# Running sums of the state space decays brought by broadcast transfers, and a second pair of banks for the gate projection

### Which function is being tuned?

```python
la = jnp.transpose((dt * a).reshape(bsz, nc, l, g, e), (0, 1, 3, 4, 2))
cum = jnp.cumsum(la, axis=-1)
...
seg = cum[..., :, None] - cum[..., None, :]
decay = jnp.exp(jnp.where(causal, seg, -jnp.inf))
cb = jnp.einsum("bclgn,bcsgn->bcgls", cc, bc)
y_diag = jnp.einsum("bcgels,bcsgep->bclgep", cb[:, :, :, None] * decay, xd)
...
y = y.reshape(bsz, s, SSM_D_INNER) * jax.nn.silu(z)
```

### Which lines change?

The running sums `cum` are turned once on TensorE, copied by VectorE, and written to a small tensor in memory. SyncE then loads them, eight heads at a time, into all 128 partitions of a buffer of the weight ring, once for each step, in a new order of the ring. ScalarE's Relu reads that buffer instead of the banks 6 and 7. The matmuls of L633 are gone. The gate projection takes the banks 5 and 0 for even groups and 6 and 7 for odd groups.

```diff
+NZ = NG * KD * GW // UW
+RAW_ORDER = [("z", z) for z in range(6)]
+for step in range(NG * NT):
+    RAW_ORDER += [("decay", step)]
+    RAW_ORDER += [("z", z) for z in (range(6, 10) if step == 0 else range(2 * step + 8, min(2 * step + 10, NZ)))]
+    RAW_ORDER += [("wo", u) for u in range(2 * (step - 4), 2 * (step - 3)) if u >= 0]
+RAW_ORDER += [("wo", u) for u in range(8, MX)]
+RAW_AT = {u: NM + n for n, u in enumerate(RAW_ORDER)}
+R_FFN = NM + len(RAW_ORDER)
...
-        Z_BANKS = (5, 0)
+        Z_BANKS = ((5, 0), (6, 7))
...
+            if n < R_FFN:
+                kind, k = RAW_ORDER[n - NM]
+                if kind == "decay":
+                    return relu_done, 2 * k + 2
+                return lo_done, (S_Z if kind == "z" else S_WO) + k - S_Z + 1
...
+                    if u == 0:
+                        sp.wait_ge(cum_out, 16)
+                    h = (u % NT) * NH + u // NT * HG
+                    load(RAW_AT["decay", u], cum_rows[h:h + HG, :].rearrange("h l -> (h l)").partition_broadcast(P))
...
+            pool.wait_ge(cumT_ready, 1)
+            g.dma_start(cum_rows, dt_T[0:NT * NH, 0:P]).then_inc(cum_out, 16)
...
+                if m == 11:
+
+                    pe.wait_ge(cum_ready, 1)
+                    tr(ps[0:NT * NH, 5, 2 * NT * NH:2 * NT * NH + P], cum[:], ident[:]).then_inc(cumT_mm, 1)
...
+                elif half == 0 and g == 1:
+                    pe.wait_ge(cb_done, 1)
                 elif half == 0:
-                    pe.wait_ge(z_done, NT * g)
+                    pe.wait_ge(z_done, NT * (g - 1))
...
-                for b in range(2):
-                    if u >= 1:
-                        pe.wait_ge(relu_done, 2 * u + b - 1)
-                    elif b == 0:
-                        pe.wait_ge(cb_done, 1)
-                    for j in range(4):
-                        h = t * NH + g * HG + b * 4 + j
-                        last = mm(ps[:, 6 + b, j * P:(j + 1) * P], la[:, h:h + 1].broadcast_to([P, P]), tri[:],
-                                  start=True, stop=True)
-                    last.then_inc(bc_mm, 1)
...
                 for b in range(2):
-                    act.wait_ge(bc_mm, 2 * u + b + 1)
+                    if b == 0:
+                        act.wait_ge(*full(RAW_AT["decay", u]))
                     if u >= 1:
                         act.wait_ge(mix_done, 2 * u + b - 1)
                     for j in range(4):
                         h = t * NH + g * HG + b * 4 + j
-                        last = A(decay[:, b, j, :], ps[:, 6 + b, j * P:(j + 1) * P], ACT.Relu,
+                        c = (b * 4 + j) * P
+                        last = A(decay[:, b, j, :], unit(RAW_AT["decay", u])[:, c:c + P], ACT.Relu,
                                  bias=cum[:, h:h + 1], scale=-1.0)
...
+                if m == 12:
+                    dve.wait_ge(cumT_mm, 1)
+                    V.tensor_copy(dt_T[0:NT * NH, 0:P], ps[0:NT * NH, 5, 2 * NT * NH:2 * NT * NH + P]).then_inc(cumT_ready, 1)
 
             dve.wait_ge(cb_mm, 1)
+            dve.wait_ge(cum_out, 16)
```

More of the change, by code:

```diff
@@ L60 @@
 assert ITEM % NRAW == 0 and ITEM % NPART == 0
-R_Z = NM
-R_WO = R_Z + NG * KD * GW // UW
-R_FFN = R_WO + MX
+NZ = NG * KD * GW // UW
[7 more added lines that the diff above has]
+R_FFN = NM + len(RAW_ORDER)
 R_KVQ = R_FFN + ITEM
@@ L248, in build_kernel @@
         pool_step, = sems("pool_step")
+        (cumT_mm, cumT_ready, cum_out) = sems("cumT_mm cumT_ready cum_out")
+        cum_rows = nc.dram_tensor("cum_rows", (NT * NH, P), F32).ap()
         (btr_mm, b_done, cb_mm, cb_done) = sems("btr_mm b_done cb_mm cb_done")
-        (xs_tr, x_done, bc_mm, relu_done, dec_done, mix_done) = sems(
-            "xs_tr x_done bc_mm relu_done dec_done mix_done")
+        (xs_tr, x_done, relu_done, dec_done, mix_done) = sems(
+            "xs_tr x_done relu_done dec_done mix_done")
         (st_mm, st_done, yd_mm, yoff_mm, y_done, sq_done, yn_done, yt_mm, yt_hi, yt_done) = sems(
@@ L290, in freed @@
         def freed(n):
-            if n < R_Z:
+            if n < NM:
                 return lo_first, n + 1
+            if n < R_FFN:
[3 more added lines that the diff above has]
+                return lo_done, (S_Z if kind == "z" else S_WO) + k - S_Z + 1
             if n < R_KVB:
-                return lo_done, n - R_Z + 1
+                return lo_done, n - R_FFN + S_FFN - S_Z + 1
             if n < R_QB:
@@ L347, in _ @@
                     gain_bias(0)
[L348 to L351, removed]
+            for kind, u in RAW_ORDER:
+                if kind == "z":
+                    load(RAW_AT["z", u], d["w_z"][u])
+                elif kind == "wo":
+                    load(RAW_AT["wo", u], d["w_out"][u])
+                else:
+                    if u == 0:
+                        sp.wait_ge(cum_out, 16)
+                    h = (u % NT) * NH + u // NT * HG
+                    load(RAW_AT["decay", u], cum_rows[h:h + HG, :].rearrange("h l -> (h l)").partition_broadcast(P))
             for c in range(NC):
@@ L590, in z_step @@
                 if u == 0:
-                    pe.wait_ge(cum_ready, 1)
+                    pe.wait_ge(cumT_ready, 1)
                     pe.wait_ge(conv_done, NM - 3)
+                elif half == 0 and g == 1:
+                    pe.wait_ge(cb_done, 1)
                 elif half == 0:
-                    pe.wait_ge(z_done, NT * g)
+                    pe.wait_ge(z_done, NT * (g - 1))
                 for j in (2 * half, 2 * half + 1):
@@ L599, in z_step @@
                         for t in range(NT):
-                            last = three(ps[:, Z_BANKS[t], :], rows_of(k, tok(t)), part(q, k % 2 * GW, (k % 2 + 1) * GW),
+                            last = three(ps[:, Z_BANKS[g % 2][t], :], rows_of(k, tok(t)), part(q, k % 2 * GW, (k % 2 + 1) * GW),
                                          k == 0, k == KD - 1)
@@ L664, in mixer_output @@
                     if t:
-                        pe.wait_ge(relu_done, 2 * NU)
+                        pe.wait_ge(cb_done, 1)
                 if t == 0:
@@ L1062, in z_silu @@
                     act.wait_ge(parts_used, S_Z + 4 * (g + 1))
-                A(z_gate[:, t, g, :], ps[:, Z_BANKS[t], :], ACT.Silu).then_inc(z_done, 1)
+                A(z_gate[:, t, g, :], ps[:, Z_BANKS[g % 2][t], :], ACT.Silu).then_inc(z_done, 1)
             def head_decays(u):
@@ L1101, in _ @@
             for z in range(NPART, NPART + 4):
-                high(R_Z + z, S_Z + z)
+                high(RAW_AT["z", z], S_Z + z)
             z_silu(0)
@@ L1122, in _ @@
                     for r in (2 * (u - NU + 5), 2 * (u - NU + 5) + 1):
-                        high(R_WO + r, S_WO + r)
+                        high(RAW_AT["wo", r], S_WO + r)
             y_channel_major(NU - 1)
@@ L1131, in h_high @@
                       ps[:, LN_BANKS[ln][t][b], :].rearrange("p (k c) -> p k c", k=4), ACT.Copy).then_inc(h_hi_done, 1)
-            for r in range(NPART, MX + NPART):
-                high(R_WO + r, S_WO + r)
+            for r in range(NPART, MX):
+                high(RAW_AT["wo", r], S_WO + r)
+            for r in range(NPART):
+                high(R_FFN + r, S_FFN + r)
             for t in range(NT):
@@ L1452, in _ @@
             for z in (NPART, NPART + 1):
-                low(R_Z + z, S_Z + z)
+                low(RAW_AT["z", z], S_Z + z)
             for u in range(NU):
@@ L1478, in _ @@
                 if u >= NU - 5:
-                    low(R_WO + u - NU + 5, S_WO + u - NU + 5)
+                    low(RAW_AT["wo", u - NU + 5], S_WO + u - NU + 5)
                 dve.wait_ge(pow_ok, u + 1)
@@ L1511, in _ @@
             dve.wait_ge(x_in, 16)
-            for r in range(5, MX + 2):
-                low(R_WO + r, S_WO + r)
+            for r in range(5, MX):
+                low(RAW_AT["wo", r], S_WO + r)
+            low(R_FFN, S_FFN)
+            low(R_FFN + 1, S_FFN + 1)
             def h_low(t, ln):
```

### What did one profiled run look like?

How to read it: one execution, slowest core, us unless ns; L and a number is a source line. 1 busy time by engine, 2 the same in 40 slices (tenths; PEclk the granted TensorE clock), 3 DMA queues, 4 the chain that set the end, 5 groups by cost and what they waited for, 6 DMA issues and landing times.

```text
span 1363.4 us, 19869 instructions
## 1 busy us (share of the span) xinstructions
PE 1301.5 (95%) x6182; PEld 1052.1 (77%) x6182; DVE 1062.5 (78%) x1419; ACT 906.5 (66%) x1268; POOL 61.5 (5%) x94
## 2 busy tenths in 40 slices
PE   7999988999998899699999999999999999999996
PEld 7988867788887765478888888888888888888884
DVE  6975775655556243699899999999999998998998
ACT  5666853444442343187888878878878888888784
POOL 4000110000000000200000000000000000000000
PEclk9999999999999899799999999999999999999998
DMA  9642225565544231599999999999999999999992
GB/s 354 227 155 94 94 75 188 165 217 182 183 157 128 80 138 48 201 343 381 353 383 383 323 410 384 342 399 376 346 407 367 349 403 352 377 376 338 408 398 99
DMA packets 103726, 374.23 MB, mean 274 GB/s; under 512 B 12032, under 2 KB 12288, under 8 KB 103040
## 3 DMA queue, kind: packets, MB, share of 16 engines
q1 hardware_dynamic: 100512, 362.11, 71.3%
q0 software_dynamic: 3168, 11.54, 3.2%
HBM read 365.74 MB, written 7.86 MB: 274 GB/s over the span
## 4 chain that ended last, share of the span: by engine, by line
PE 87%; DVE 6%; ACT 3%; issue 2%; DMA 1%; POOL 1%; POOLq 0%; SPq 0%; ACTq 0%; DVEq 0%
PE ps L529 26%; PE ps L531 25%; PE ps L530 25%; PE ps L521 3%; PE ps L897 2%; PE ps L958 2%; DVE w_lo L1334 1%; ACT w_hi L1017 1%; ACT work L1074 1%; PE ps L865 1%; DMA raw<-w_xbc_dram 1%; PE ps L927 1%; POOL pow_out_t L460 0%; DVE bn L1495 0%; DVE h_lo L1519 0%
## 5 line engine op out<-in xcount | busy, mean ns | idle before, releaser
L1750 DVE TENSOR_TENSOR w_lo<-raw,w_hi 128x1024 fp32r<-128x1024 f32 x528 | 635.2, 1223 | 58.8 <-ACT w_hi L1264 46.2
L1264 ACT ACTIVATE w_hi<-raw 128x1024 fp32r<-128x1024 f32 x528 | 555.8, 1060 | 101.6 <-PE ps L531 97.6
L529 PE MATMUL ps<-w_hi,h_hi 128*128 128x512 f32 (+1 forms) x976 | 391.2, 401 | 8.2 <-DVE h_lo L1519 4.8
L531 PE MATMUL ps<-w_hi,h_lo 128*128 128x512 f32 (+1 forms) x976 | 381.0, 390 | 0.0
L530 PE MATMUL ps<-w_lo,h_hi 128*128 128x512 f32 (+1 forms) x976 | 379.4, 389 | 0.0
L529 PEld LDWEIGHTS ps<-w_hi,h_hi 128*128 128x128 f32 x976 | 183.7, 188 | 43.9 <-DVE h_lo L1519 4.2
L531 PEld LDWEIGHTS ps<-w_hi,h_lo 128*128 128x128 f32 x976 | 183.6, 188 | 39.7
L530 PEld LDWEIGHTS ps<-w_lo,h_hi 128*128 128x128 f32 x976 | 184.2, 189 | 35.1
L529 PE MATMUL ps<-w_hi,hid_hi 128*128 128x512 f32 x440 | 176.2, 400 | 3.2 <-DVE hid_lo L1544 1.5
L1017 ACT ACTIVATE w_hi<-raw 128x1024 fp32r<-128x1024 f32 (+1 forms) x134 | 138.1, 1044 | 61.5 <-PE ps L531 54.7
L530 PE MATMUL ps<-w_lo,hid_hi 128*128 128x512 f32 x440 | 174.7, 397 | 0.0
(11 more groups left out here) (288 smaller groups left out, 1199.8 us busy)
## 6 DMA issues: line engine op xcount, KB each, us to landing
raw<-w_moe_gu_dram SPq DMA_DIRECT2D x356, 512.0 KB, 5.6
raw<-w_moe_dn_dram SPq DMA_DIRECT2D x176, 512.0 KB, 5.8
raw<-w_ffn_gu_dram SPq DMA_DIRECT2D x44, 512.0 KB, 4.4
raw<-w_xbc_dram SPq DMA_DIRECT2D x24, 512.0 KB, 9.8
raw<-w_ffn_dn_dram SPq DMA_DIRECT2D x22, 512.0 KB, 4.6
raw<-w_z_dram SPq DMA_DIRECT2D x16, 512.0 KB, 4.3
raw<-w_out_dram SPq DMA_DIRECT2D x16, 512.0 KB, 3.4
ln_gb<-ln_gb_dram SPq DMA_DIRECT2D x4, 1024.0 KB, 8.0
```

Of the source, the lines that this page charges most:

```text
L529: mm(outp, a[0], b[0], start=first, stop=False)
L531: return mm(outp, a[1], b[0], start=False, stop=last)
L1264: A(w_hi[:, (S_MOE + r) % NPART, :], unit(R_MOE + r), ACT.Copy).then_inc(hi_done, 1)
L1750: TT(w_lo[:, (S_MOE + r) % NPART, :], unit(R_MOE + r), w_hi[:, (S_MOE + r) % NPART, :].bitcast(F32), ALU.subtract)\
```

### How fast was the old version?

| what | value |
| --- | --- |
| median time | 1360.99 us |
| the profiled execution's own time | 1365.18 us |
| its span | 1363.4 us |
| mean granted TensorE clock | 0.985 |
| TensorE busy | 1301.5 us (95%) |
| VectorE busy | 1062.5 us (78%) |
| ScalarE busy | 906.5 us (66%) |

### Did it help?

New time over old: 0.994, so faster.

The kernel after takes 1354.21 us as the median of 8 runs (1352.78 to 1357.76), the kernel before 1360.99 us (8 runs, 1360.27 to 1365.3). The ratio is 0.994, with a 95% interval of 0.9925 to 0.9956: about 0.6% faster, 6.8 us by the medians. The median lies inside the range that was given, with the right sign. The kernel before falls into two groups of times in every set of runs, about 1359 to 1362 us and 1363 to 1367 us, and its profiled execution (1365.18 us) is of the upper one, so the two traces differ by more than the medians do. What made it faster is another matter, and most of this document is about that.

The account below looks back on a forecast made before the run. The prediction took TensorE to set the pace in the state space section, with ScalarE next. Of 15.5 us saved there, 4.8 us from middle steps and some 6 us from outer ones made about 10.5 us: 1350.5 us, range 1344 to 1357.

Parts of the forecast that it names:

- The sum: State space section, TensorE alone: removed matmuls and ended Silu waits give 15.5 us, of which about 10.5 us reach the end.
- Four outer steps: Outer four of eight state space steps: nearly the full 1.7 us or more each, some 6 us with the 1.38 us wait.
- the wait of 1.38 us: Gate projection on TensorE: its longer wait for Silu, which the second pair of banks removes, counted with the outer steps.
- 13.7 us to the removed matmuls: State space section: sixteen matmuls of L633 a step take 1.71 us on TensorE, 13.7 us over eight steps, all removed.
- 1.8 us to the second pair of banks: Gate projection: the second pair removes its waits for Silu, 1.38 and 0.42 us.
- TensorE setting the pace: State space section, about 95 to 197 us: TensorE sets the pace, busy 10.3 us of an 11.3 us step.
- Not all of it reaches the end: State space section: of TensorE's 15.5 us only about 10.5 us shorten the kernel, as engines wait for each other.
- ScalarE as the next limit: State space steps: without L633 TensorE needs 8.5 us a step, so ScalarE, busy 9.5 us, becomes the limit.
- the four middle steps: Middle four of eight state space steps: about 10.1 us each instead of 11.3, which gives back 4.8 us.
- Nothing lost or gained behind the section: After the state space section: the gain of about 10.5 us carries to the kernel's end unchanged.
- The way to the other side: Weight ring: late decay rows or lost room delay splits 2 us a step, 16 us against 10.5: 1366 us; slower 0.08.

### Why was the prediction right in its time and wrong in its cause?

The main cause of the measured gain is the second pair of banks for the gate projection. With the same amount of matmuls at the same place, one pair took 1.0024 of the kernel before and two pairs 0.9945. Removing the matmuls is by itself worth nothing measurable: with two pairs the kernel took 0.9945 with their time put back on TensorE, where nobody reads them, and 0.994 without; with one pair 1.0034 with and 1.0026 without. The second pair is worth about 11 us by these ratios (0.9945 against 1.0024), more than the whole gain of 6.8 us, since the rest of the change costs time: with the transfers, one pair and the matmuls at their old place the kernel took 1.0034, some 4.6 us more than before. The change of source for the decays still has its part, as it frees the second pair.

- Forecast: 1350.5 us, 1344 to 1357. Measured: 1354.2 us, a gain of 6.8 us where 10.5 were forecast. The sign and the range held. That is in part luck: the largest credit was given to the wrong part, the second pair was taken at a sixth of its worth, and what the rest of the change costs was left out. The sum does not add up either. Four outer steps of 1.7 us are 6.8 us and with the wait of 1.38 us 8.2 us, where the prediction has 6 us, and 6 and 4.8 us are 10.8 us and not 10.5 us; by its own terms it would have forecast 13.0 us, 1348.0 us.
- The sum credited 13.7 us to the removed matmuls and 1.8 us to the second pair of banks. This is the step that failed, in both terms. The 1.8 us were the waits for Silu as the trace before showed them, 1.38 and 0.42 us. But the matmuls stood in the same stretch ahead of the gate matmuls and covered the rest of that wait: with one pair and no matmuls it was 7.3 us (3.9 and 3.4 us). A wait that is short because other work covers it says nothing of what it costs once that work is removed. With the matmuls held at a later place, taking one pair instead of two made the section 11.3 us longer, 6.6 us by the two waits and up to 5.4 us by the clock.
- The prediction began with TensorE setting the pace in this section. It was busy 97.5 of 104.7 us in the section before, so 7.2 us were waits already. With two pairs and the matmuls' time put back, waits were 1.6 us and the clock 1.00: there TensorE does set the pace, and taking its work away moves the limit at once to VectorE. The waits rose by 7.9 us.
- "Not all of it reaches the end" was right. Its reason named ScalarE as the next limit; with two pairs of banks that is wrong, as all of the 9.5 us of TensorE's waits in the section of the kernel after end with VectorE. With one pair and no matmuls ScalarE does hold TensorE up, by the 7.3 us of its Silu. Taking away VectorE's wait for GpSimd shortened the section from 97.1 to 92.1 us, though the time over the kernel fell by only 2 us, within overlapping intervals.
- The split over the steps failed too. The forecast was 4.8 us from the four middle steps (10.1 us each) and 6 us from the four outer ones. Measured at the products with the mixing matrices, the first two steps gained 8.3 us on the kernel before; steps 2 to 4 took 10.2 us each, close to the forecast, but step 5 took 13.1 us, which leaves 1.2 us for the four middle ones; the last two lost 1.8 us.
- The clock was in no term of the sum. TensorE with less work and more waits was granted 0.93 in the section instead of 0.98, 6.8 us lost instead of 2.1. It shows where the lead, the time by which the same work comes sooner than in the kernel before, shrank from 11.1 us at step 4 to 7.6 us at the section's end: the gate matmuls of step 5 took 1.6 us more than at full clock, and the stretch between the last two sets of transposes back took 10.46 us (177.72 to 188.18) against 8.93 before (186.90 to 195.83), 1.5 us more at the lower clock.
- "Nothing lost or gained behind the section" held nearly: the lead was 7.6 us at the end of the section and 7.1 us at the first SwiGLU transposes after it (250.06 against 257.12), and the medians differ by 6.8 us. The two traces end 9.4 us apart (1354.0 against 1363.4 us); the clock differs between them in later work that the change leaves alone (0.95 against 0.93 over 200 us), and single runs of the kernel before differ by up to 5 us in one set (1360.27 to 1365.3).
- The way to the other side that the prediction named, decay rows that come late or take the room of weights, at 16 us, did not occur. Without the transfers the ratio was 0.9935 against 0.994, and the trace after has no wait of ScalarE for them. The transfers matter in another way: they free the banks 6 and 7, without which there is no second pair.

What stays open: the matmuls at their old place could not be combined with two pairs of banks, since both need the banks 6 and 7, so the two parts were crossed with the matmuls at a later place. With one pair and the matmuls at their old place the transfers made the kernel 0.34% slower than before. ScalarE was busy 75.3 us in that section instead of 73.0, and its Relu over the transferred rows is slower (below), 2.1 us over eight steps; that this is the reason is argued, not shown. Since the matmuls were put back at a place where TensorE waits anyway, what they would cost with two pairs at another place is not shown either.

### What carries over to other kernels?

When a change removes work from the busiest engine, ask which waits that work covered, and what the wait would be without it: the wait in the trace is only the part that sticks out. Work and a wait can fill the same time, so that removing the work alone gains nothing, while removing the wait gains even with the work still there; when a change does both, cross them before crediting one. The quickest test of whether removed work mattered is to put it back where nobody reads it: here 14.7 us of matmuls came back at no measurable cost. A free buffer may be worth more than the work whose removal freed it.

### What did the runs show of the hardware that was not expected?

- With two pairs of banks, a section of nearly the same length ran at a granted clock of 1.00 with the matmuls put back and at 0.93 without them. Idle pieces of 0.5 to 2.2 us, none longer, came ahead of the stretches at 1.2 GHz. With one pair and no matmuls there were idle pieces of up to 3.9 us, 15.2 us in all, and the clock was 0.86. The Trainium skill, page "TensorE: Matmul & The Clock Gate", section "A second HAM failure mode: psum-queue depth-cycling", tells of such oscillation from frequent short idle times; the traces here agree, with 0.93 against 1.00.
- ScalarE's eight Relu operations of 128 x 128 took 2.18 us when they read the banks of TensorE's results and 2.44 us when they read the transferred rows in `raw`, 0.26 us more a step. The transfers are not the reason: without them, with the Relu reading the identity matrix in on-chip memory, they took 2.44 us as well.

Kernel before, timeline of ScalarE:
```profile
96.74 2.18 ACT L1074 ACTIVATE work<-ps,cum 128x128 f32<-128x128 f32 x8 [1.98 <-PE ps L633]
```
Kernel after:
```profile
94.58 2.44 ACT L1093 ACTIVATE work<-raw,cum 128x128 f32<-128x128 f32 x8
```
- The Trainium skill, page "ScalarE: Activation LUTs", section "Step-by-step: what each stage is for", says that ScalarE writes to PSUM, where the banks lie, faster than to SBUF, the other on-chip memory. No run here shows that for the output; for the input the two rows above do show the order, 2.18 against 2.44 us.
